# An encoder layer on eight cores: the first tile's output projection beside the last normalisation, the second values in 15 pieces, the reciprocal a batch later

### What is the reference?

```python
def reference(x, positions, norm_ffn1, w_gate1, ..., norm_final):
    cos, sin = rope_tables(positions)
    x = x + 0.5 * swiglu(rms_norm(x, norm_ffn1), w_gate1, w_up1, w_down1)
    x = x + mixer(rms_norm(x, norm_mix), w_in, a_sink, w_out, cos, sin)
    x = x + 0.5 * swiglu(rms_norm(x, norm_ffn2), w_gate2, w_up2, w_down2)
    return rms_norm(x, norm_final)

def mixer(h, w_in, a_sink, w_out, cos, sin):
    aq, ak, av, bq, bk, bv = split(h @ w_in)      # rope on aq, ak, bq, bk
    a_out = banded_attention(aq, ak, av, 128, sink=a_sink)           # group A: 8 heads, 2 kv heads
    outs, lses = dilated_window_attention(bq, bk, bv, w, d)          # group B: 8 heads,
                 for (w, d) in ((128, 1), (512, 4), (2048, 16))      # merged by softmax of lses
    return concat(a_out, b_out) @ w_out
```

### What does the change do?

1. The second values come in 15 pieces of 4 to 6 blocks (a block is 128 tokens of 520 values in bf16), one for each of the supers 8 to 22. Before, there were seven parts of 5 to 17 blocks, for supers 8 to 14.
2. VectorE takes a super's reciprocal 6 batches after the super's end instead of 5; `normalize` stays at 15.
3. The four `cats` subtiles of the first tile are loaded at super 28, two residual subtiles at super 30 and two at the end of attention, into parts of the query and key buffers that are free by then. TensorE projects the first tile as soon as the last outputs are copied out. VectorE adds the residual for it before the last `normalize`. ScalarE queues the first two quarters of the gate and up weights at the end of attention, SyncE the others ahead of its `attn_done`; the other engines have none. The down weights wait also for the first tile's norm.

```diff
-        V_SECOND = {8: ("d1", None), 9: ("d4", 0), 10: ("d4", 1), 11: ("d4", 2), 12: ("d4", 3), 13: ("d16", 0), 14: ("d16", 1)}
+        V_SECOND = [(c, n, 1, 1984 + 128 * c, 1, 128, a_lw1) for c, n in ((0, 6), (6, 6), (12, 5))]
+        V_SECOND += [(17 + 5 * b, 5, 1, 1792 + b, 4, 512, a_lw4) for b in range(4)]
+        V_SECOND += [(37 + w + 2 * r, 4, 2, (1024, 3072)[w] + r, 16, 1, a_lw16) for w in range(2) for r in range(0, 16, 4)]
...
-                due[su["end"] + 5] = su["i"]
+                due[su["end"] + 6] = su["i"]
...
-                if i in late:
+                if i in late and late[i] < NSUP - 1:
                     normalize(late[i])
+            for k in range(4):
+                dve_x_add(e, k)
+            normalize(NSUP - 1)
...
-                if s in V_SECOND:
-                    load_v(e, 1, (V_SECOND[s][0],), V_SECOND[s][1])
+                if 8 <= s < 8 + len(V_SECOND):
+                    vblocks(e, *V_SECOND[s - 8])
...
+                if s == 28:
+                    for sl in range(2):
+                        e.wait_ge(a_cs[sl], 16 * 12)
+                    for k in range(4):
+                        load_cat(e, k)
+                if s == 30:
+                    e.wait_ge(a_O, SUPERS[29]["end"])
+                    for k in range(2):
+                        load_x(e, k)
...
-            return g_act + k * DM * 2 if k < 4 else g_cat
+            return o_q1[k // 2] + 4096 + k % 2 * DM * 2 if k < 4 else g_cat
...
-            return g_act + 4 * DM * 2 + (k - 2) * DM * 4 if k in (2, 3) else g_xn[k % 2]
+            return o_K[k // 2] + k % 2 * DM * 4 if k < 4 else g_xn[k % 2]
...
             e.wait_ge(o_wo_s, 16)
+            e.wait_ge(a_E, NBAT)
+            for b in range(4):
+                e.wait_ge(a_ev[b], NSUP)
             for s in range(4):
                 oproj(s)
...
                 e.wait_ge(g_s_rc, k + 1)
                 if k:
                     e.wait_ge(g_s_tr, k)
+                else:
+                    e.wait_ge(a_cm, NSUP - 1)
+                    e.wait_ge(a_cs[0], 16 * (NSUP // 2))
...
+            e.wait_ge(a_O, NBAT)
+            for k in (2, 3):
+                load_x(e, k)
             e.wait_ge(c_gu, 16 * 64)
             gate_up_weights(e, 0)
+            gate_up_weights(e, 1)
             for s in range(4):
                 stats(s)
...
-            for k in range(4):
-                load_cat(k)
-                load_x(k)
-            e.wait_ge(c_gu, 16 * 64)
-            for g in range(1, 4):
+            for g in range(2, 4):
                 gate_up_weights(e, g)
+            attn_done(e)
             e.dma_start(out=A32(g_fgain, [[1, DM]]), in_=DR(gains_d, 3 * DM, [[0, P], [1, DM]])).then_inc(g_s_gain, 16)
             e.wait_ge(c_wd2, 16 * 22)
+            e.wait_ge(g_s_h, 4)
+            for sl in range(2):
+                e.wait_ge(o_st[sl], 32)
```

More of the change, by code:

```diff
@@ L1032, in vblocks, with load_v @@
                         in_=DR(v_d, tok * VROW, [[tok_step * VROW, n], [blk_tok * VROW, nblk], [1, VW]])).then_inc(s, 16)
-        def load_v(e, hf, kinds, part=None):
+        def load_v(e, kinds):
             if "d1" in kinds:
[L1037 to L1042, removed]
-            if "d4" in kinds:
[L1044 to L1050, removed]
-            if "d16" in kinds:
[L1052 to L1063, removed]
@@ L1066, in build_program @@
-        V_SECOND = {8: ("d1", None), 9: ("d4", 0), 10: ("d4", 1), 11: ("d4", 2), 12: ("d4", 3), 13: ("d16", 0), 14: ("d16", 1)}
+                vblocks(e, 1, 16, 1, 64, 1, 128, a_lv1)
+                vblocks(e, 0, 1, 1, 0, 1, 128, a_lv1, n=64)
+            if "d4" in kinds:
+                for b in range(4):
+                    vblocks(e, 17 + 5 * b + 1, 4, 1, 256 + b, 4, 512, a_lv4)
+                vblocks(e, 17, 4, 5, 0, 4, 1, a_lv4, n=64)
+            if "d16" in kinds:
+                vblocks(e, 38, 16, 2, 1024, 16, 1, a_lv16)
+                vblocks(e, 37, 16, 2, 0, 16, 1, a_lv16, n=64)
@@ L1068, in build_program @@
+        V_SECOND = [(c, n, 1, 1984 + 128 * c, 1, 128, a_lw1) for c, n in ((0, 6), (6, 6), (12, 5))]
+        V_SECOND += [(17 + 5 * b, 5, 1, 1792 + b, 4, 512, a_lw4) for b in range(4)]
+        V_SECOND += [(37 + w + 2 * r, 4, 2, (1024, 3072)[w] + r, 16, 1, a_lw16) for w in range(2) for r in range(0, 16, 4)]
         V_CNT = {0: {"d1": (a_lv1, 32), "d4": (a_lv4, 80), "d16": (a_lv16, 32)},
-                 1: {"d1": (a_lw1, 32), "d4": (a_lw4, 64), "d16": (a_lw16, 64)}}
+                 1: {"d1": (a_lw1, 48), "d4": (a_lw4, 64), "d16": (a_lw16, 128)}}
@@ L1245, in sp_attn_first @@
                 e.wait_ge(p_st[sl], 16 * len(range(sl, 17, NV)))
-            load_v(e, 0, ("d1",))
+            load_v(e, ("d1",))
             for sl in range(NG):
@@ L1257, in sp_attn @@
             e.wait_ge(p_vam, NVA)
-            load_v(e, 0, ("d4", "d16"))
+            load_v(e, ("d4", "d16"))
             e.wait_ge(a_zq, 4)
@@ L1420, in stats @@
                 e.wait_ge(o_r, 2 * k + 2)
-                e.activation(out=junk, in_=A32(g_x_at(k), [[1, DM]]), func=AF.Square, scale=1.0 / 32.0,
-                             accum_out=ss).then_inc(g_s_sq, 1)
+                e.activation(out=A16(g_act, [[1, DM]]) if k < 4 else junk, in_=A32(g_x_at(k), [[1, DM]]), func=AF.Square,
+                             scale=1.0 / 32.0, accum_out=ss).then_inc(g_s_sq, 1)
                 e.wait_ge(g_s_sq, k + 1)
@@ L1469, in act_last, with dve_x_add @@
                     e.activation(out=ss, in_=ss, func=AF.Sqrt, bias=EPS, scale=1.0).then_inc(g_s_frt, 1)
-        def dve_last(e):
[L1472 to L1488, removed]
+        def dve_x_add(e, k):
+            if k < 4:
+                e.wait_ge(o_xl0[k], 16)
+            else:
+                e.wait_ge(o_xl[k % 2], 16 * (k // 2 - 1))
+            for hh in range(2):
+                m = 2 * k + hh
+                e.wait_ge(o_mm, m + 1)
+                xh = A32(g_x_at(k) + hh * 2048, [[1, 512]])
+                e.tensor_tensor(out=xh, in0=PS32(m % 4, [[1, 512]]), in1=xh, op=ALU.add).then_inc(o_r, 1)
+            ss = A32(o_small + 4 * k, [[1, 1]])
+            e.wait_ge(g_s_rt, k + 1)
+            e.reciprocal(out=ss, in_=ss).then_inc(g_s_rc, 1)
+        def dve_last(e):
             for sl in range(2):
@@ L1500, in dve_last @@
                     if i + 1 < NT2:
-                        add(k + 4)
+                        dve_x_add(e, k + 4)
                     xr = g_xr[k % 2]
@@ L1536, in gate_up_weights, with load_cat, load_x @@
                             in_=DR(w_d, g * 704, [[DFF, P], [P * DFF, NDC], [1, 704]])).then_inc(g_s_w[g], 16)
-        def sp_last(e):
[L1539 to L1548, removed]
+        def load_cat(e, k):
+            if k > 4:
+                e.wait_ge(o_mm, 2 * k)
+            e.dma_start(out=A16(g_cat_at(k), [[1, DM]]),
+                        in_=DR(cat_d, k * P * 1024, [[1024, P], [1, 1024]])).then_inc(o_cl0[k] if k < 4 else o_cl, 16)
+        def load_x(e, k):
+            if k >= 4:
+                e.wait_ge(o_st[k % 2], 16 * (k // 2))
+                e.wait_ge(g_s_h, k - 1)
+            e.dma_start(out=A32(g_x_at(k), [[1, DM]]), in_=rows(x1_d, k)).then_inc(o_xl0[k] if k < 4 else o_xl[k % 2], 16)
+        def sp_last(e):
             def load_xr(k):
@@ L1572, in sp_last @@
                 if more:
-                    load_cat(4 * i + 4)
-                    load_x(4 * i + 4)
-                    load_x(4 * i + 5)
+                    load_cat(e, 4 * i + 4)
+                    load_x(e, 4 * i + 4)
+                    load_x(e, 4 * i + 5)
                 for s in range(4):
                     if more and s < 3:
-                        load_cat(4 * i + 5 + s)
+                        load_cat(e, 4 * i + 5 + s)
                     if more and s < 2:
-                        load_x(4 * i + 6 + s)
+                        load_x(e, 4 * i + 6 + s)
                     if s < 2:
@@ L1594, in _ @@
             pe_attn(e)
-            attn_done(e)
             pe_last(e)
```

### What does the profiler show before the change?

The page is one execution under the profiler, slowest core; times in us unless marked ns, Lnnn a source line. Parts: engine busy times, 40 slices in busy tenths (PEclk is TensorE's granted clock), DMA queues, the critical chain, the costliest instruction groups (busy, mean ns, idle before and its releaser), DMA issues.

```text
span 3100.8 us, 45347 instructions; the slowest of 8 cores (3073.8 to 3100.8 us)
## 1 busy us (share of the span) xinstructions
PE 2873.0 (93%) x16200; PEld 1441.9 (47%) x16200; DVE 1051.2 (34%) x1792; ACT 1081.5 (35%) x1577; POOL 625.9 (20%) x578
## 2 busy tenths in 40 slices
PE   4999999999999999999979667779999999999998
PEld 1344444444444444455567336634444444444443
DVE  3112222212212211577657557612222222222222
ACT  3312322312312312445468667622231322213221
POOL 1012233323323322677510100000000000000000
PEclk9789999999999999999999889889999999999999
DMA  9824643333333334744563665393130311203111
GB/s 186 165 74 126 149 131 121 97 110 111 103 111 114 104 98 138 231 151 132 160 163 85 157 162 131 81 289 115 52 104 31 110 56 68 92 31 123 44 63 41
DMA packets 140568, 357.34 MB, mean 115 GB/s; under 512 B 27246, under 2 KB 70718, under 8 KB 136158
## 3 DMA queue, kind: packets, MB, share of 16 engines
q1 hardware_dynamic: 91614, 194.65, 21.7%
q0 software_dynamic: 45024, 146.94, 17.2%
q10 hardware_dynamic: 3712, 12.85, 1.4%
HBM read 277.44 MB, written 115.84 MB: 127 GB/s over the span
## 4 chain that ended last, share of the span: by engine, by line
PE 80%; DMA 8%; ACT 4%; DVE 3%; issue 3%; POOL 1%; SPq 1%; another core or an unknown queue 0%; ACTq 0%; DVEq 0%; POOLq 0%
PE ps L411 12%; PE ps L417 12%; PE ps L432 12%; PE ps L1387 10%; PE ps L1393 10%; PE ps L1409 8%; PE ps L742 5%; PE ps L1358 3%; ACT big L1160 3%; DMA big<-big 2%; PE ps L1085 2%; PE ps L1113 2%; PE ps L753 2%; DMA rdens<-big 1%; DMA qks<-big 1%
## 5 line engine op out<-in xcount | busy, mean ns | idle before, releaser
L411 PE MATMUL ps<-big 128*128 128x512 bf16 x1760 | 428.4, 388 | 11.1 <-ACT big L447 9.7
L417 PE MATMUL ps<-big 128*128 128x512 bf16 x1760 | 426.0, 386 | 0.0
L432 PE MATMUL ps<-big 128*128 128x512 bf16 x1760 | 392.2, 386 | 16.0 <-DVE big L470 9.4
L447 ACT ACTIVATE big<-ps 128x512 f32<-128x512 f32 x220 | 131.3, 597 | 781.5 <-PE ps L411 778.8
L470 DVE TENSOR_TENSOR big<-big,ps 128x512 bf16<-128x512 f32 x220 | 151.2, 687 | 550.1 <-PE ps L417 527.7
L1387 PE MATMUL ps<-big 128*128 128x512 bf16 x1408 | 333.9, 380 | 1.6 <-DMA big<-w_up_b 1.6
L1160 ACT ACTIVATE big<-ps 128x1024 bf16<-128x1024 f32 (+3 forms) x328 | 290.3, 916 | 121.8 <-PE ps L1085 119.8
L1393 PE MATMUL ps<-big 128*128 128x512 bf16 x1408 | 332.6, 379 | 0.0
L1409 PE MATMUL ps<-big 128*128 128x512 bf16 x1408 | 309.8, 379 | 1.0 <-DVE big L1496 1.0
L1113 PE MATMUL ps<-big 128*65 128x64 bf16 (+5 forms) x2296 | 207.4, 229 | 90.4 <-DVE big L1219 65.5
L432 PEld LDWEIGHTS ps<-big 128*128 128x128 bf16 x1760 | 173.8, 99 | 233.1 <-issue 49.1
(11 more groups left out here) (104 smaller groups left out, 2496.7 us busy)
## 6 DMA issues: line engine op xcount, KB each, us to landing
big<-x1s SPq DMA_DIRECT2D x104, 512.0 KB, 4.8
big<-x SPq DMA_DIRECT2D x80, 512.0 KB, 5.3
x1s<-big POOLq DMA_DIRECT2D x72, 512.0 KB, 3.3
big<-rdens SPq DMA_DIRECT2D x32, 512.0 KB, 4.9
out<-big POOLq DMA_DIRECT2D x32, 512.0 KB, 3.0
qks<-big SPq DMA_DIRECT2D x113, 128.0 KB, 2.1
big<-w_gate POOLq DMA_DIRECT2D x32, 352.0 KB, 4.1
big<-w_up POOLq DMA_DIRECT2D x32, 352.0 KB, 3.7
```

The source lines that it names most:

```text
L411: ins = e.matmul(out=PS32(f % 2, [[1, TT]]), lhsT=A16(F.wg + (dc * DFF + f * P) * 2, [[1, P]]), rhs=A16(hT + dc * TT * 2, [[1, TT]]), star ...
L417: ins = e.matmul(out=PS32(2 + f % 2, [[1, TT]]), lhsT=A16(F.wu + (dc * DFF + f * P) * 2, [[1, P]]), rhs=A16(hT + dc * TT * 2, [[1, TT]]), ...
L432: ins = e.matmul(out=PS32(4 + m % 3, [[1, 512]]), lhsT=A16(F.act + (f * TT + s * P) * 2, [[1, P]]), rhs=A16(F.wd + (f * DM + hf * 512) * 2 ...
```

### What were the times without the change?

| | |
|---|---|
| time, median of 3 runs | 3091.41 us (3087.04 to 3174.86) |
| profiled execution, its own time | 3102.38 us |
| span of its slowest core (core 1) | 3100.8 us |
| spans of the eight cores | 3073.8 to 3100.8 us |
| mean granted TensorE clock | 0.968 to 0.979 |
| PE, busy share of the span | 93% |
| ACT, DVE, POOL | 35%, 34%, 20% |
| attention, first reciprocal to last normalisation (core 1) | 1599 to 2014 us |

### What happened to the run time?

The kernel needs nearly the same time, 0.44% less.

| | before | after |
|---|---|---|
| time, median of 8 runs of each | 3091.89 us | 3076.97 us |
| ratio of after to before | | 0.9956 (95% interval 0.9943 to 0.9968) |
| profiled execution, its own time | 3102.38 us | 3080.05 us |
| spans of its eight cores | 3073.8 to 3100.8 us | 3054.3 to 3078.5 us |

What follows compares the result with a forecast made beforehand. TensorE was taken to bound the kernel (93% of the span) but to starve where the change acts. 3091 less 22 (second values) less 17 (handover) gave 3052 us, 8 times in 10 between 3030 and 3074.

Steps and rivals of the forecast that it cites:

- The second values: Group A supers: VectorE's waits for denominators fall from 38.5 us to 16, fifteen pieces at 1 us each; 22 us gained.
- the handover: Attention's last matmul to the first feed-forward matmul: feed-forward starts from about 2033 instead of 2050.56, 17 us gained.
- The wait that was put at nothing: Last stage, feed-forward: the prediction had no term for a wait there, and took nothing off TensorE's own work.
- the hold: At the handover ScalarE is held about 12 us issuing weights before the first sum of squares; without it 26 us gained.
- The way to the other side that was named: Attention and handover: last reciprocal's trip and denominators slow, ScalarE held over 30 us, both gains go; about 3100 us.

### Why was the prediction wrong?

The forecast was 3052 us, 39 us less than before, in 3030 to 3074. Measured were 3077 us and 14 us less (ratio 0.9956, 0.9943 to 0.9968). **Two steps of the forecast failed, and they are of about the same size: it put at nothing a wait in the last stage that cost 11 us, and it booked 22 us of VectorE's waits as time where the stage gave 7.** A third, the handover, was right in kind and 5 us too high.

**The wait that was put at nothing.** The forecast let the last stage run as before. There VectorE waits for the stores of the first tile's residual before its first product of the feed-forward. GpSimd queues these behind the last store of attention's outputs, in both kernels. The change moved VectorE's last normalisation, which that store needs, behind the four residual adds: it came 32.0 us after attention's last matmul in place of 10.8 (medians over the cores), and the first residual store at 42.1 us in place of 28.3, while the feed-forward's start moved 12 us nearer. TensorE then stood 8.3 to 10.2 us on each core and went on at a lower clock, and the last stage, from the first feed-forward matmul to the end, took 1061 us in place of 1050. With that wait alone taken out the kernel took 0.9909 of before (0.9884 to 0.9933), 28 us less in place of 14, and the last stage 1049.6 us. The wait was also idle: it guarded buffers that the change itself had moved. The chain that made the stores late is read in the traces; what the wait cost is shown by the run.

**The second values.** The forecast took VectorE's 38.5 us of waits for denominators, let the change leave 16 of them (fifteen pieces of 1 us are 15), and booked the difference, 22 us, as time. The waits came out as forecast, 16.4 us on the same core, which was in part luck, as they were spread otherwise. The step that failed is the price: over the cores the waits fell by 16.8 us and the stage in which they lie, 16 supers of group A, by 6.8. Undoing one part at a time shows more. Taking the reciprocal a batch later, on top of the old seven parts, took 11 us off the waits (33.4 to 22.3) and nothing off the stage (183.0 to 183.4); VectorE stood for ScalarE's exponentials instead (31.6 us in place of 22.4 on one core). Cutting the parts into 15 pieces, with the reciprocal where it was, took 6 us off the waits and 8.5 off the stage (to 174.5; one profile's median is good to about 2 us). So within what the profiles resolve the pieces did all of it. They did not cost 1 us each: most cost nothing to see, and three waits of mostly 4 to 6 us are left on most cores, each behind a load of the next queries and keys. One of these, behind super 19, is new in its size, 3.6 to 5.1 us on seven cores: with the values all loaded by super 14 and the same late reciprocal, that load left 1.2 us on one core of eight and nothing on the others.

**The handover.** The forecast put the feed-forward's start at 2033 in place of 2050.56, because ScalarE would be held about 12 us while it queues two quarters of the weights, and the four subtiles would take about 19 us more. On the same core ScalarE's gap was 13.99 us, and from attention's last matmul to the first of the feed-forward 37.2 us passed where the forecast has 32; before it was 49.6. The gain is 12.4 us instead of 17, since the gap was 2 us longer and the subtiles took 22 us (1987.83 to 2009.84). But only the last 5.0 us of the gap were lost to the queueing: until then ScalarE would have waited for VectorE's first residual add, and VectorE had waited 4.2 us for the last denominators, which now travel beside the early weights and residual loads. The forecast gave the hold 9 us; with one quarter on SyncE's queue instead, which took away most of it, the handover fell to 30.7 and 30.8 us in two profiles, against 37.3. So the hold lies on the path with 6.6 us, though the kernel's time does not resolve it. Of this hold the Trainium skill, in "DMA: Bandwidth & Descriptors", section "Issuing engines are not separate DMA queues", says that queueing DMAs on several engines saves only the sequencer's time to initiate them, "which is usually small relative to the DMA itself". Here it was not small: two of ScalarE's issues took 6.81 and 4.05 us, on an engine that had work on the path, where the transfers landed some 19 to 23 us after their issue.

The sum of the terms as they were measured, in medians over the cores: -6.8 for the stage with the second values, -2.9 for the rest of attention (some 1 us of it only because the reciprocal from which it is counted is taken a batch later), -11.8 for the handover, +11.3 for the last stage, which makes -10.2; the spans differ by 11.4, the times by 14. The way to the other side that was named came in one part only. With the early weights and residual loads beside it the last reciprocal's trip did become slower: SyncE waited 5.6 us for its store in place of 1.5 (medians over the cores). But ScalarE was held 14 us and not over 30, and the waits for denominators fell by half, so neither gain went in the way described.

**What stays open.** The later reciprocal's effect on the kernel's time was not measured, only its stage, where it is about 1 us. Why 11 us less of waits leave the stage as it was is not shown: SyncE asks for the next denominators only after this super's reciprocals have been stored, but no run changed that order. Nor was the last normalisation put back ahead of the residual adds, or GpSimd's wait taken from the residual stores; the cost of that order alone is not measured. And with the old seven parts the kernel's ratio rose by 0.5%, some 16 us, where the stage explains 7; two of its five times, 22 us above the other three, make up the rest, and why they were longer is not known.

### What carries over to other kernels?

When work is moved ahead of a barrier, follow every wait that used to be met before anybody came to it: a store guard that cost nothing when the reader came late cost 9 us and a slower clock when the reader came early and the stores late, and it may guard a buffer that has moved. Ask also what stands behind an instruction that was moved back in its engine's order; here a store on another engine hung on it.

A row of waits is a place, not a price. Moving the waiting instruction a batch later made the row 11 us smaller and left the stage as it was; cutting the transfers took 6 us off the row and 8.5 off the stage. Before a sum of waits is booked, ask what the engine will wait for next, whether the thing waited for is asked for only after the same engine's last result, and which transfer holds the queue.

### What did the runs show of the hardware?

- Queueing a transfer can hold the engine that queues it: ScalarE's four issues of 1.4 MB took 0.40, 2.62, 6.81 and 4.05 us, SyncE's last two 10.92 and 7.88 us. ScalarE's first sum of squares came 13.99 us after its work before, the last 5.0 us with its input there.
- A store of 8 KB behind 1 MB in the same queue was waited for 7.3 us while GpSimd loaded values beside it. Behind a load of 1.5 MB it took 5.96 us with a piece of values and 3.83 us without one; with neither near, 1.5 us.
- A stop of 9 us on TensorE was followed by the lower clock: eight matmuls in 3.57 us, then 2.90, then 1.89. Of the 11.3 us given back in the last stage some 9 are the stop, and these two groups are 2.7 us longer than at full clock.
